# Delta stage of a hybrid decoder: inverse products, copies and sums in another order

**Profile.** One profiled execution on the slowest core, in us unless ns is written; L12 is line 12 of the kernel. 1 busy time (PEld: TensorE's weight loads), 2 busy tenths in 40 slices (PEclk: granted clock), 3 DMA queues, 4 the chain that ended last, 5 costly groups with the idle time before them and its releaser, 6 DMA issues.

```text
span 1577.0 us, 30031 instructions; the slowest of 8 cores (1564.9 to 1577.0 us)
## 1 busy us (share of the span) xinstructions
PE 1435.5 (91%) x9476; PEld 839.2 (53%) x9476; DVE 1006.1 (64%) x1802; ACT 791.5 (50%) x1942; POOL 300.4 (19%) x298
## 2 busy tenths in 40 slices
PE   3889878888888999999889999999999999999997
PEld 2557635555555455556545555554545545554543
DVE  4688827887887577878832323334776655665668
ACT  4586636666666788888741333334312311320345
POOL 2223245554553000000002212212001000000000
PEclk9898869999998999999989999999999999999999
DMA  8600220121114414221592202219624123314125
GB/s 164 155 22 2 32 42 20 37 54 29 32 39 74 95 54 99 64 81 56 123 198 83 66 28 81 67 41 199 212 41 54 20 33 42 48 20 54 21 41 200
DMA packets 94291, 111.31 MB, mean 71 GB/s; under 512 B 6382, under 2 KB 77550, under 8 KB 94070
## 3 DMA queue, kind: packets, MB, share of 16 engines
q0 software_dynamic: 44768, 37.28, 16.7%
q1 hardware_dynamic: 47556, 71.27, 14.3%
q10 hardware_dynamic: 1816, 0.85, 0.2%
HBM read 115.62 MB, written 31.04 MB: 93 GB/s over the span
## 4 chain that ended last, share of the span: by engine, by line
PE 69%; DVE 8%; issue 5%; ACT 4%; POOL 0%; DVEq 0%; DMA 0%; ACTq 0%; POOLq 0%; SPq 0%
PE pb L113 67%; PE pb L116 2%; DVE Sb L130 1%; ACT on L119 1%; DVE P L122 1%; DVE gtmp L122 1%; DVE tm L122 1%; DVE khT L122 1%; ACT L119 1%; DVE vn L122 1%; ACT A L119 1%; ACT vb L119 0%; DVE obT L122 0%; ACT fE L119 0%; DVE A0b L130 0%
## 5 line engine op out<-in xcount | busy, mean ns | idle before, releaser
L113 PE MATMUL pb<-hT,wsl 128*128 128x416 bf16 (+3 forms) x2336 | 415.4, 340 | 8.6 <-DVE cv L130 7.5
L113 PEld LDWEIGHTS pb<-hT,wsl 128*128 128x128 bf16 x2336 | 232.0, 102 | 181.3 <-issue 19.9
L119 ACT ACTIVATE preF<-pb 128x416 f32<-128x416 f32 x110 | 56.5, 523 | 277.5 <-PE pb L113 277.5
L113 PE MATMUL pb<-wsl,aT 128*128 128x512 bf16 (+1 forms) x748 | 164.4, 381 | 0.5 <-DVE aT L122 0.5
L122 DVE TENSOR_TENSOR x<-x,pb 128x512 f32<-128x512 f32 (+1 forms) x136 | 93.3, 686 | 57.1 <-PE pb L113 55.7
L130 DVE SCALAR_TENSOR_TENSOR cv<-pb,pq,cv 128x384 f32<-128x384 f32 (+4 forms) x216 | 107.3, 564 | 23.4 <-ACT cv L119 23.3
L113 PEld LDWEIGHTS pb<-wsl,aT 128*128 128x128 bf16 (+1 forms) x748 | 72.6, 98 | 91.5 <-issue 6.8
L122 DVE TENSOR_TENSOR aT<-gu,pb 128x416 bf16<-128x416 bf16 x110 | 61.9, 585 | 89.1 <-PE pb L113 53.0
L130 DVE SCALAR_TENSOR_TENSOR cvf<-preF,pw,cvf 128x2064 f32<-128x2064 f32 x44 | 104.2, 2368 | 4.6
L113 PE MATMUL pb<-hT,wfl 128*128 128x416 bf16 x320 | 75.8, 389 | 9.7 <-PEq L766 5.7
L122 DVE TENSOR_TENSOR sB<-pb,sB 128x416 f32<-128x416 f32 x40 | 23.6, 590 | 80.6 <-ACT sB L119 80.6
(11 more groups left out here) (329 smaller groups left out, 2818.6 us busy)
## 6 DMA issues: line engine op xcount, KB each, us to landing
wsl<-w_ffn_in POOLq DMA_DIRECT2D x22, 512.0 KB, 7.7
xst<-xp SPq DMA_DIRECT2D x16, 512.0 KB, 12.3
Sg<-sg SPq DMA_DIRECT2D x16, 512.0 KB, 4.5
ng_s<-Sgn SPq DMA_DIRECT2D x16, 512.0 KB, 3.2
x1d<-xr SPq DMA_DIRECT2D x16, 512.0 KB, 4.9
x<-x1d SPq DMA_DIRECT2D x16, 512.0 KB, 15.8
xr<-xp SPq DMA_DIRECT2D x15, 512.0 KB, 4.0
y_p<-preF SPq DMA_DIRECT2D x15, 512.0 KB, 2.7
```

What stands on the lines that cost most here:

```text
L113: return pe.matmul(out, lhsT=lhsT, rhs=rhs, start=first, stop=last)
L119: return act.activation(out=out, in_=in_, func=func, **kw)
```

**Starting point.**

| | before |
|---|---|
| time, median of 3 | 1577.88 us (1575.86 to 1758.96) |
| profiled execution, its time | 1578.58 us |
| its span on the slowest core | 1577.0 us |
| spans of the 8 cores | 1564.9 to 1577.0 us |
| delta stage, by the first and last products of P | 211.8 to 507.1 us |
| PE, DVE, ACT, POOL busy over the span | 91%, 64%, 50%, 19% |

**Reference program.**

```python
def _delta_chunk_step(S, inp):
    q, k, v, g, beta = inp
    G = jnp.cumsum(g, axis=-1)
    decay = jnp.exp(jnp.where(causal, G[..., :, None] - G[..., None, :], -jnp.inf))
    kb = k * beta[..., None]
    M = jnp.where(strict, jnp.einsum('bhid,bhjd->bhij', kb, k) * decay, 0.0)
    T = lax.linalg.triangular_solve(eye + M, eye, left_side=True, lower=True)
    u = jnp.einsum('bhij,bhje->bhie', T, v * beta[..., None])
    w = jnp.einsum('bhij,bhjd->bhid', T, kb * jnp.exp(G)[..., None])
    v_new = u - jnp.einsum('bhcd,bhde->bhce', w, S)
    attn = jnp.einsum('bhid,bhjd->bhij', q, k) * decay
    o = (jnp.einsum('bhcd,bhde->bhce', q * jnp.exp(G)[..., None], S)
         + jnp.einsum('bhij,bhje->bhie', attn, v_new))
    gl = G[..., -1]
    S = (S * jnp.exp(gl)[..., None, None]
         + jnp.einsum('bhcd,bhce->bhde', k * jnp.exp(gl[..., None] - G)[..., None], v_new))
    return S, o

# _block (one layer): the mixer with this scan, a second mixer (GLA), then the conv-FFN
    x = x + mix @ w_o
    h = rmsnorm(x, norm_ffn)
    u, gf = jnp.split(h @ w_ffn_in, [D_FF], axis=-1)
    x = x + (jax.nn.gelu(u) * gf) @ w_ffn_out
```

**Modification.** On TensorE the first inverse product of the tile Q goes from between the last square of U and the transposes of k and v to behind u, w, the k-k product of F and the decode product; it now waits until ScalarE has copied u out of bank 4. The k and v transposes of U go ahead of its last square. The transpose of A0 goes ahead of the second inverse product. On ScalarE the copy of U's last power goes ahead of the exponentials of G, u is copied right after one of the two decay exponentials, the copy of the fill product goes behind the sums of squares, and the other decay exponential goes to the end of the step. On VectorE the state sum S goes behind P and B, A0 ahead of the begun tile's P, and the third P ahead of the normalised output. Operations, shapes and data are the same.

```diff
--- before.py
+++ after.py
@@ -1041,18 +1041,12 @@
                 pe.wait_ge(a_AB, hi(t, k))
             if k == 0:
                 pe.wait_ge(g_P0, t + 1)
-                if t >= 2:
-                    pe.wait_ge(d_PB, hi(t - 1, 3))
-                elif t:
-                    pe.wait_ge(d_PA, 3)
+                if t:
+                    pe.wait_ge(a_u, t)
             elif k < 4:
                 pe.wait_ge(d_PA, lo(t, k - 1))
-                if k == 1 and t:
-                    pe.wait_ge(a_u, t)
             else:
                 pe.wait_ge(d_PB, hi(t, 3))
-                if t < 16:
-                    pe.wait_ge(d_PA, lo(t + 1, 0))
             for h in range(4):
                 i = mm(heads(4)[0:n, h, 0:n], A_of(k + 1)[0:n, h, 0:n], P_of(t, k)[0:n, h, 0:n])
             i.then_inc(p_YA if k < 3 else p_YB, 1)
@@ -1079,7 +1073,7 @@
             if t:
                 pe.wait_ge(d_PB, hi(t, 4))
             else:
-                pe.wait_ge(d_PA, lo(1, 0))
+                pe.wait_ge(d_PA, lo(0, 2))
             if t < 16:
                 pe.wait_ge(a_AA, lo(t + 1, 1))
             for h in range(4):
@@ -1218,12 +1212,10 @@
                     pe_inverse(U, 3)
                 if first:
                     pe_G(F)
+                if fin_:
+                    pe_kv(U)
                 if deep:
                     pe_square(U, 4)
-                if inv:
-                    pe_inverse(Q, 0)
-                if fin_:
-                    pe_kv(U)
                 if rec:
                     pe_kvo(R)
                 if deep:
@@ -1242,22 +1234,27 @@
                 if dec:
                     pe_dec_ks(b)
                 if inv:
+                    pe_inverse(Q, 0)
+                    pe_square(Q, 2)
+                if first:
+                    pe_trA(F)
+                if inv:
                     pe_inverse(Q, 1)
-                    pe_square(Q, 2)
                 pe_fill(step, 2)
                 if inv:
                     pe_inverse(Q, 2)
-                if first:
-                    pe_trA(F)
                 if dec and b < 15:
                     pe_dec_bc(b)
             pe_delta_last()
 
 
-        def act_decays(t):
+        def act_El(t):
             n = TILES[t][1]
             act.wait_ge(g_msk, t + 1)
             af(El[0:n, :, 0:n], El[0:n, :, 0:n], AF.Exp, scale=-1.0).then_inc(a_El, 1)
+
+        def act_Eu(t):
+            n = TILES[t][1]
             af(Eu[0:n, :, 0:n], Eu[0:n, :, 0:n], AF.Exp).then_inc(a_El, 1)
 
         def act_eG(t):
@@ -1400,32 +1397,33 @@
                     act_A(Q, 0)
                 if R >= 1:
                     act_oT(R - 1)
+                if deep:
+                    act_A(U, 4)
                 if first:
                     act_eG(F)
-                if deep:
-                    act_A(U, 4)
                 if fin_:
                     act_vk(U)
                 if inv:
                     act_A(Q, 1)
                 if first:
-                    act_decays(F)
-                act_fill(step, 1)
+                    act_El(F)
                 if fin_:
                     act_u(U)
                 if deep:
                     act_off(U)
+                if rec:
+                    act_sumsq_o(R)
                 if dec:
                     act_dec_ks(b)
-                if rec:
-                    act_sumsq_o(R)
-                    act_Sbf(R)
+                act_fill(step, 1)
                 if inv:
                     act_A(Q, 2)
                 if rec:
+                    act_Sbf(R)
                     act_norm_o(R)
                 if first:
                     act_B0(F)
+                    act_Eu(F)
                 act_fill(step, 2)
             act_delta_last()
 
@@ -1609,30 +1607,29 @@
                     dve_P(U, 3)
                 if first:
                     dve_tm(F)
-                if inv:
-                    dve_P(Q, 0)
                 if fin_:
                     dve_kd(U)
-                if rec:
-                    dve_S(R)
                 if deep:
                     dve_P(U, 4)
                 if inv:
                     dve_B(Q, 1)
+                if rec:
+                    dve_S(R)
                 if fin_:
                     dve_wT(U)
+                if first:
+                    dve_A0(F)
+                if inv:
+                    dve_P(Q, 0)
                 if dec:
                     dve_dec_err(b)
                 if rec:
                     dve_oq(R)
                 if inv:
                     dve_P(Q, 1)
-                if first:
-                    dve_A0(F)
+                    dve_P(Q, 2)
                 if rec:
                     dve_on(R)
-                if inv:
-                    dve_P(Q, 2)
                 if dec:
                     dve_dec_dt(b)
             dve_delta_last()
```

**Estimate beforehand.** The prediction took TensorE's short waits, nearly all at the inverse products, as the delta stage's bound: 2.56 us less 0.4 and 0.8 us leaves about 1.3 us a step, times some 16 steps 21 us, so 1557 us, range 1543 to 1571 us.

**Outcome.** Change in run time: -1.2%.

The changed kernel takes 1559.9 us (median of 5 runs, from 1554.87), against 1577.88 us before. The ratio is 0.9881, with a 95% interval of 0.9858 to 0.9903: about 18 us less, faster by more than the noise and by less than 2%. Two of the five runs (1580.96 and 1737.34 us) were in the chip's slower state and are left out of the ratio; the other three took 1554.87, 1557.3 and 1559.9 us. The profiled execution took 1557.3 us; its slowest core spans 1555.5 us, with 1544.7 to 1555.5 us over the eight cores.

What follows compares the result with a forecast made beforehand.

Steps and rivals of the forecast that it cites:

- What bounds the stage: Delta stage: no engine full; TensorE busiest, 15.0 of about 17.5 us a step, in short waits nearly all at inverse products.
- The four waits: TensorE gaps in one delta step: begun tile's first product, last product, third product, transpose of A0; together 2.56 us.
- The wait for bank 4: Begun tile's first inverse product waits 0.53 us only because bank 4 still holds the older tile's product.
- the wait for A0: TensorE waits 0.65 us at the transpose of A0; starting A0 earlier attacks it.
- The wait for the last power: Last inverse product waits 0.66 us for the power that ScalarE copies behind the exponentials of G.
- that at the third product: TensorE waits 0.72 us at the third inverse product; putting the fill between second and third product attacks it.
- the second product: In exchange it waits on VectorE for A0 then P, behind the k-k product; 0.4 us estimated left there.
- new or remaining waits elsewhere: With VectorE more crowded and some steps lacking a fill, 0.8 us a step.
- 1.3 us a step: Delta stage: gain left per step after the 0.4 us and 0.8 us of waits are set against the 2.56 us.
- the multiplication by 16 equal steps: Delta stage: 1.3 us a step times some 16 full steps gives 21 us.
- 21 us forecast: Whole gain, all in the delta stage; later stages unchanged and merely starting earlier; 1577.9 us becomes 1557 us.
- The strongest way to be slower: TensorE waits 1.8 us before the second product, gaps return elsewhere, each step 0.4 us longer: 1584 us.

**Why the prediction was right in its time and uneven in its steps.**

The main cause of the measured gain, stated outright: TensorE, the fullest engine of the delta stage, waited less between its products. In a typical late step its work stayed the same (14.73 us before, 14.68 us after) while its waits fell from 2.41 to 1.07 us and the step from 17.14 to 15.79 us. On the median core the delta stage went from 312.2 to 294.2 us; of the parts, each a median of its own, the nine late steps gave 10.7 us, the six early ones 3.9 us, filling the pipeline 2.2 us.

- **What bounds the stage: right.** The prediction took TensorE, with short waits at the inverse products, as the bound. Its step was read too long: 15.0 us busy of 17.5 us is half of a window of 35 us, which is wider than two steps; from mark to mark a late step took 17.14 to 17.30 us, with 14.7 us busy. The idle time ahead of those products fell from 22.3 to 5.6 us over some twelve steps, and the stage shortened with it. What follows the delta stage took 1066 and 1067 us.
- **The four waits: right that all would shrink.** The wait for bank 4 and the wait for A0 are gone. The wait for the last power fell from 0.66 to 0.28 us, that at the third product, which now has the fill ahead of it, from 0.57 us to nothing in the late steps, and the second product, with A0 and P ahead of it on VectorE, got 0.21 us, where 0.4 us was estimated. For new and remaining waits elsewhere the prediction allowed 0.8 us; in a typical late step they were 0.86 us (0.31 us for VectorE's copy of B, 0.28 us for the last power, 0.27 us ahead of u and w).
- **1.3 us a step: right for the late steps, too much for the early ones.** Measured over the eight cores: 1.4 us in five typical late steps, 0.3 to 0.6 us in the first five steps, 1.8 us in each of the two between them, and 0.6 and 0.2 us in the last two. The step of the prediction that failed is the multiplication by 16 equal steps: its four waits were read from late steps at full clock, and the early steps differ in two ways. First, they have no fill ahead of the products for u and w. The other waits had kept TensorE back; with them gone it reaches u and w sooner, while ScalarE's copy of A is still to come, and waits 1.76 us in one piece instead of 1.10 us. Second, the clock. In the first two early steps of before it was at full speed on most cores; after the change it is at half level for over 3 us in each early step, and there the same products take 14.58 us instead of 13.35 us. In these steps the waits fell by 3.66 - 2.35 = 1.31 us, as forecast, and the clock took most of it back. In the next steps the clock was at half level for some time in each step before the change too, and the longer products had already covered the waits at the third product and at A0, so there was less to take away. Over all six early steps of one core TensorE's busy time stayed the same (84.35 and 84.14 us, at a mean clock of 0.92 and 0.90) and its idle time fell from 20.6 to 16.7 us, 0.66 us a step.
- **What the clock is worth in the early steps: shown by a move of one fill.** With the second fill of these steps put ahead of u and w the six steps took 94.8 instead of 100.9 us on the median core, at a mean clock of about 0.96 instead of 0.90, and the kernel took 1550.43 us, some 9 us less than with the change alone. TensorE's busy time fell by 3.6 us for the same work and its idle time by 2.6 us. So more than half of what the fill brought there was the clock.
- **The size: 21 us forecast, 18 us measured.** The steps brought 14.6 us and not 21, by the medians of the two stretches. Filling the pipeline, which the sum had left out, brought 2.2 us more. That the sum still came within 3 us is in part luck: the shortfall of the early steps met a gain that had not been counted.
- **The strongest way to be slower (A0 and P in a row on VectorE stop TensorE for 1.8 us): did not happen.** With A0 put back behind the second P the kernel was some 6 us slower, so the early A0 is a gain.

The prediction treated the waits as independent terms, and that is wrong. Undoing one part at a time in the changed kernel made the delta stage of the median core longer by 6 us (last power copied late), 12 us (first product back) and 8 us (A0 late): 26 us, more than the 18 us that all the parts bring. And the first product's move alone, put into the kernel before, brought 4 us, although undoing it gave back the whole gain in the timed ratio (1.0013, interval 0.9990 to 1.0037). Two things are behind this. The waits follow each other on one engine. When one is removed TensorE comes sooner to the next and waits longer there: with the last power copied late, its product waits 1.47 us in the otherwise changed kernel, and 0.66 us before. And the clock moves with the order: with the first product's move alone the six early steps had a mean clock of 0.85 against 0.92 before, and took 105.6 us against 104.8, though TensorE was idle for 2.2 us less in them. ScalarE's part alone (u copied at once, one exponential at the end) is worth nothing that the time shows: with it undone the kernel took 1559.14 us, and the stage of the median core about 1 us more.

The section on HAM oscillation in the page "TensorE: Matmul & The Clock Gate" of the Trainium skill describes such a pattern: a wait between two bursts of products lets the array's clock fall to half rate, so that the next burst starts slow, in each turn of a loop. This case's trace agrees in the pattern, with 0.50 in each early step after the change; the page's example has DMA waits of several microseconds there, and here the longest wait of such a step was 1.76 to 2.12 us. The same page's section "Loop structure matters more than you think" says of a copy out of PSUM that it "doesn't break PE warmth", in a loop whose next products follow immediately. Here they did not: the product behind the copy of A waited for it 1.76 us, and the clock fell; in the late steps, where a fill stood between, it waited 0.27 us and the clock stayed at 1.00.

Left open: what exactly lets the clock fall. The same early step of before, with the same waits of 0.53, 0.66 and 1.1 to 1.2 us, ran at 1.00 on six cores and at 0.90 on two. With the first product back in its old place, one core of the profiled execution alternated between late steps of 16.4 us at full clock and 17.8 us at 0.90, while most others stayed at 16.33 us. In eight of that kernel's ten runs the slowest core, which was core 1, 2 or 4, had a mean clock of 0.951 to 0.959, where most cores had 0.96 or more. Why these cores and not the rest was not tried. In the profiled execution the alternation explains 5 us of the slowest core's excess over the median core; most of the rest is that it began the stage some 9 us later.

**What to carry to other kernels.**

When several short waits follow each other on the fullest engine, price a step of the whole chain, not each wait: here one move alone brought 4 us, and undoing the same move cost 20 us. Price each kind of step by itself, at the clock that it runs at, above all those that lack a filler ahead of a wait. Look at where the idle time collects: here less idle time, but more of it in one piece, went with a lower clock of TensorE, and a filler put right there brought 9 us.

**What the runs showed of the hardware that was not expected.**

After the change each of the first five early steps had one wait of 1.76 to 2.12 us, on every core, and in each the granted clock fell to 0.50, in the step shown about 2 us after the products resumed and for over 3 us. With a fill put there the longest wait of such a step was 0.95 us, and most of them ran at 1.00. But the length of the longest wait does not decide alone. Before the change a step with 3.66 us of TensorE waits in five pieces, the longest 1.10 us, ran at 1.00 on core 5; with the same waits the clock fell in that step on cores 2 and 3, and on every core in the three steps after it, none with a wait above about 1.2 us. With the first product back in its old place, on one core the clock fell in every second late step with no wait above 0.62 us. With ScalarE's part undone it fell to a mean of 0.90 in one late step on three of the eight cores, with no wait above 0.35 us on the one looked at (core 5).
